# HGRN decays of two heads multiplied with keys and queries in one operation each, every fourth slab

## The chip, the cores and the metric

One NeuronCore of a Trainium2 chip runs the whole kernel. The metric is device microseconds of one execution. An execution of the kernel before takes 491.25 us (median of three, 491.23 to 491.64). Engines are named as the profile names them: PE (matmul), PEld (its weight load), DVE (vector engine), ACT (scalar engine), POOL (GpSimd), SP (the queue that issues most transfers).

## The reference

One decoder layer with three token mixers that read the same normalised input through one wide projection `w_in`. The change touches the third mixer, a gated linear recurrence with 8 heads of 128 channels. Cut to what matters:

```python
def hgrn2_mixer(q, f_logits, inp, lb):
    f = lb + (1.0 - lb) * jax.nn.sigmoid(f_logits)     # forget gate, (B, T, 8, 128)
    logf, k = jnp.log(f), 1.0 - f
    def step(S, xs):                                   # chunks of 64 tokens
        qq, kk, lf, vv = xs
        A = jnp.cumsum(lf, axis=2)
        o_inter = jnp.einsum('bhtd,bhde->bhte', qq * jnp.exp(A), S)
        rel = jnp.where(tri[:, :, None], A[:, :, :, None, :] - A[:, :, None, :, :], -jnp.inf)
        att = jnp.einsum('bhtd,bhsd,bhtsd->bhts', qq, kk, jnp.exp(rel))
        o_intra = jnp.einsum('bhts,bhse->bhte', att, vv)
        ...
        return S, o_inter + o_intra
```

T is 256 tokens, the model width 1024, everything in float32. Each token sees the tokens before it, weighted by query times key times the decay between the two tokens.

## The kernel before, in words

**Slabs.** All large projections are cut into slabs of 256 columns: `w_in` (51 slabs), `w_branch` (12) and `w_out` (4), 67 in a fixed list `SLABS`. The weight of a slab is loaded by SP into `W` (three buffers). ACT rounds it into `WH` (L420, called `hi`), DVE subtracts to get the rest `WL` (L603, called `lo`), and PE multiplies the two halves with the two halves of the input, 48 matmuls a slab (L970, `product(s)`). So PE can't begin `product(s)` before DVE's `lo(s)` is done. The program of each engine is one loop over slabs written out by hand, and engines meet only through semaphores.

**Which slab is which.** 0 to 3 are the forget gates of two heads each (`f`), 4 to 11 alternate between queries (`hq`) and values (`hv`) of two heads, 12 and 13 are `kc` and `vc`, 14 and 15 `vs` and `vw`, 16 is the narrow `gate` slab (48 columns, 24 matmuls), 17 is `q` part 2, 18 to 21 `bv`. This text calls slab number s "slab s".

**The recurrence.** For each pair p of heads (p = 0 to 3), DVE runs prefix sums of the log decays (L624) at slabs 2, 6, 10 and 14. POOL then takes differences of these sums for six block sizes (128, 64, 32, 16, 8, 4) into one of two buffers `QK` (L348, L350, L352), for two heads at once. For pairs 2 and 3 it first waits until PE is done with the scores of the pair two before, since the buffer is the same. ACT applies the exponential to the pair (L433 to L439) at slabs 6, 10, 14, 18. DVE multiplies these decays with the keys `HK` and the queries `HQ`, for one head at a time: six block sizes with one operation on the key half (L648) and one on the query half (L649), each of 128 partitions x 128 elements, and two operations of 128 x 256 for the smallest blocks (L651, L652), 14 in all. Head h is done at slab 7 + 2h. PE then takes the scores of head h in slabs 9 + 2h and 10 + 2h (L995 to L999, `hg_scores`), one half of the tokens (a "unit") in each; DVE picks the valid parts of them with masks (L708 to L716), and PE multiplies with the values one slab later (L1011, L1013, `hg_values`).

**Order on DVE in slab s, for slabs 10 to 25:** masks of the unit whose scores PE took at the start of the slab (`early`), then `lo(s + 1)`, then `mix(s)` (output copy of a head L636, prefix sums, normalisation L639, and at odd slabs from 7 to 21 the 14 multiplications), then `read(s)`, which waits for the end of `product(s)` and copies its result out of PSUM. In slabs 7 and 8 the order is `mix`, `read`, then `lo(s + 2)`: `lo(9)` is behind the multiplications of slab 7.

**Order on PE in slab s:** `mix(s)` (scores of one unit, values of the one before), then `product(s)`.

The semaphore `s_hmul` counts the finished multiplications. PE waits for it before the first scores of a head (L986), and ACT before it overwrites keys with the queries of the attention part (L526).

Of the kernel before, what the change touches and what calls it, by code (L numbers as in the profile page):

```python
# [8 lines left out]
ALU = mybir.AluOpType  # L9
# [14 lines left out]
HG = 8  # L24
# [4 lines left out]
SMALL_K, SMALL_Q = NLV, NLV + 1  # L29
# [50 lines left out]
U0 = 9  # L80
# [8 lines left out]
def trunk(nc, x, small, consts, w_in, cmp_w, pool_w, w_branch, w_out, post_norm, out):  # L89
# [14 lines left out]
    with ctx:  # L104
# [3 lines left out]
        def sem(name):  # L108
            return ctx.enter_context(nc.semaphore(name))
# [33 lines left out]
        HK = R[:, 0, :].rearrange("p (h t) -> p h t", h=HG)  # L143
        HA = R[:, 1, :].rearrange("p (h t) -> p h t", h=HG)
        HQ = R[:, 2, :].rearrange("p (h t) -> p h t", h=HG)
        HV = R[:, 3, :].rearrange("p (i n) -> p i n", i=TT)
        QK = [R[:, 4 + 2 * b:6 + 2 * b, :].rearrange("p a (l h t) -> p (a l) h t", h=2, t=T) for b in range(2)]
# [63 lines left out]
        s_ln, s_hexp, s_hsq, s_hrs = sem("hg_ln"), sem("hg_exp"), sem("hg_sq"), sem("hg_rstd")  # L211
# [5 lines left out]
        s_fk, s_scan, s_hmul, s_hmask = sem("f_done"), sem("hg_scan"), sem("hg_mul"), sem("hg_masked")  # L217
# [21 lines left out]
        def bank(s):  # L239
            return ps[:, s % 2, :]  # L240
# [15 lines left out]
        def query_halves(s):  # L256

            n = SLABS[s][1]
            q = QS[n // 2][:].rearrange("p (m e) t -> p m e t", e=2)[:, 2 * (n % 2):2 * (n % 2) + 2]
            b = bank(s).rearrange("p (m t) -> p m t", m=2)  # L260
            return [(b[64 * e:64 * e + 64], q[64 * e:64 * e + 64, :, e], q[64 - 64 * e:128 - 64 * e, :, e])
                    for e in range(2)]

        def key_halves(s, part):

            a = 0 if SLABS[s][0] == "ks" else 1
            k = KS[:, part, :, a].rearrange("p (m e) t -> p m e t", e=2)
            b = bank(s).rearrange("p (m t) -> p m t", m=2)
            return [(b[64 * e:64 * e + 64], k[64 * e:64 * e + 64, :, e], k[64 - 64 * e:128 - 64 * e, :, e])
                    for e in range(2)]  # L270
# [136 lines left out]
        def _(act):  # L407
# [100 lines left out]
            def read(s):  # L508
                kind, n = SLABS[s][:2]
                if kind not in BY_ACT:  # L510
                    return
                act.wait_ge(s_prod, s + 1)
                if kind == "f":
                    act.activation(OC[:, 2 * n:2 * n + 2, :].rearrange("p c t -> p (c t)"), bank(s),
                                   ACT.Sigmoid).then_inc(s_read_a, 1)
                elif kind == "gate":
                    act.activation(GL[0:GATES, :], bank(s)[0:GATES, 0:T], ACT.Tanh, scale=0.5).then_inc(s_read_a, 1)
                elif kind == "bv":
                    act.wait_ge(s_sub, 4)
                    act.activation(BV[:, 2 * n:2 * n + 2, :].rearrange("p c t -> p (c t)"), bank(s),  # L520
                                   ACT.Copy).then_inc(s_read_a, 1)
                elif kind == "q":
                    if n < 2:
                        act.wait_ge(s_hp, 12)
                    else:
                        act.wait_ge(s_hmul, 4 * (n - 1))  # L526
                    for src, own, other in query_halves(s):
                        last = act.activation(own, src, ACT.Copy)
                    last.then_inc(s_read_a, 1)
                elif kind in ("ks", "kw"):  # L530
                    act.wait_ge(s_hp, NU)
                    for src, own, other in key_halves(s, 0):
                        act.activation(own, src, ACT.Copy)
                        last = act.activation(other, src, ACT.Copy)
                    last.then_inc(s_read_a, 1)
                elif kind in ("silu", "merge"):
                    if s == WHERE[("silu", 0, 2)]:
                        act.wait_ge(s_hn, HG)
                    if s >= WHERE[("silu", 2, 2)]:
                        act.wait_ge(s_read_v, DVE_READS[s - 1] - (0 if SLABS[s - 1][0] == "branch" else 1))  # L540
                    act.activation(TG[:, tslot(s), :], bank(s), ACT.Tanh, scale=0.5).then_inc(s_read_a, 1)  # L541
                else:
                    if n:
                        act.wait_ge(s_read_a, ACT_READS[s - 1])
                    else:
                        act.activation(st_q[:, 0:1], st_eps, ACT.Sqrt)
                    for i in range(TT):
                        last = act.activation(PP[:, i, 0:256], bank(s)[:, 256 * i:256 * i + 256], ACT.Square,
                                              accum_out=st_o[:, i, n:n + 1])
                    last.then_inc(s_read_a, 1)  # L550
# [22 lines left out]
            for s in range(NS - 1):  # L573
                mix(s)
                read(s)
                if s == LAST:
                    merged_hi(3)
                if s + 3 < NS:
                    hi(s + 3)
# [10 lines left out]
        def _(dve):  # L590
# [27 lines left out]
            def mix(s):  # L618
                if s in SCAN_AT:
                    p = SCAN_AT.index(s)  # L620
# [12 lines left out]
                for h in range(HG):  # L633
# [3 lines left out]
                    if s == U0 + 5 + 4 * (h // 2):  # L637
                        dve.wait_ge(s_hrs, h // 2 + 1)
                        dve.scalar_tensor_tensor(out=OC[:, h, :], in0=OC[:, h, :], scalar=st_hn[:, h:h + 1], in1=RS[:, h % 2],  # L639
                                                 op0=ALU.mult, op1=ALU.mult).then_inc(s_hn, 1)  # L640
                for h in range(HG):
                    if s == U0 - 2 + 2 * h:
                        dve.wait_ge(s_hexp, h // 2 + 1)
                        for i, b in enumerate(LEVELS):
                            ev = QK[h // 2 % 2][:, i, h % 2].rearrange("p (n w) -> p n w", w=2 * b)
                            kv = HK[:, h].rearrange("p (n w) -> p n w", w=2 * b)
                            qv = HQ[:, h].rearrange("p (n w) -> p n w", w=2 * b)
                            dve.tensor_tensor(ev[:, :, 0:b], ev[:, :, 0:b], kv[:, :, 0:b], ALU.mult)  # L648
                            dve.tensor_tensor(ev[:, :, b:2 * b], ev[:, :, b:2 * b], qv[:, :, b:2 * b], ALU.mult)  # L649
                        sk, sq_ = QK[h // 2 % 2][:, SMALL_K, h % 2], QK[h // 2 % 2][:, SMALL_Q, h % 2]  # L650
                        dve.tensor_tensor(sk, sk, HK[:, h], ALU.mult)  # L651
                        dve.tensor_tensor(sq_, sq_, HQ[:, h], ALU.mult).then_inc(s_hmul, 1)  # L652
                if s == CK:
                    dve.wait_ge(s_ckh, 1)
                    for half in range(2):
# [26 lines left out]
                if s >= 1 and SLABS[s - 1][0] == "silu":  # L682
                    n, b = SLABS[s - 1][1], SLABS[s - 1][4]
# [214 lines left out]
            for s in range(NS - 1):  # L898

                early(s)  # L900
                if mixing(s - 1):
                    lo(s + 1)
                mix(s)
                read(s)
                if s == LAST:
                    merged_lo(3)
                if s + 2 < NS and not mixing(s):
                    lo(s + 2)
                late(s)

            dve.wait_ge(s_xr, 16)
            n = slice(SLAB * 3, D)
# [12 lines left out]
        def _(pe):  # L925
# [56 lines left out]
            def hg_scores(u):  # L982
                h, i = u // 2, u % 2
                p, hp = h // 2, h % 2
                if i == 0:
                    pe.wait_ge(s_hmul, h + 1)  # L986
                if u >= 2:
                    pe.wait_ge(s_hmask, u - 1)
                b0 = 2 + 2 * (u % 2)
                q = QK[p % 2]  # L990
                for lv in range(1, NLV):
                    b = LEVELS[lv]
                    t = q[:, lv, hp, P * i:P * i + P]
                    up = t.rearrange("p (n w) -> p n w", w=2 * b)[:, :, b:2 * b]
                    pe.matmul(ps[:, b0, 64 * (lv - 1):64 * lv], t, up, start=(lv == 1), stop=False)  # L995
                mm = pe.matmul(ps[:, b0, K_BLOCK:K_BLOCK + P], q[:, SMALL_K, hp, P * i:P * i + P],
                               q[:, SMALL_Q, hp, P * i:P * i + P], start=False, stop=True)
                if i:
                    mm = pe.matmul(ps[:, b0 + 1, 0:P], q[:, 0, hp, 0:P], q[:, 0, hp, P:T], start=True, stop=True)  # L999
                mm.then_inc(s_hp, 1)  # L1000
# [30 lines left out]
            def mix(s):  # L1031
                if 0 <= s - U0 < NU:
                    hg_scores(s - U0)
# [147 lines left out]
def tslot(s):  # L1181

    return s % 2
# [60 lines left out]
```

## Time and profile before

| | kernel before |
|---|---|
| median of three executions | 491.25 us |
| the profiled execution | 491.25 us, of which the span is 489.4 us |
| PE busy | 474.8 us (97%) |
| DVE busy | 359.8 us (74%), 647 instructions |
| ACT busy | 255.9 us (52%) |
| POOL busy | 157.4 us (32%) |
| mean granted clock of PE | 0.999 |

The span is the time from the first to the last recorded activity. Busy time of PE is modelled from pipelined matmuls, so that gaps, not the share, tell where PE waits. A row of the timeline gives the start in us from the span's start, the duration in us, the engine, the line, the operation with its output and inputs, and in brackets how long the engine sat idle before and what released it.

### The profile page before, as it was taken

The page shows a single profiled execution, that of the slowest core. Times are in us where ns is not written, and L with a number is a line of the kernel's source. Part 1 is how long each engine was busy: PE and PEld are TensorE (multiplying, and loading weights), DVE is VectorE, ACT ScalarE, POOL GpSimd, SP SyncE. Part 2 cuts the span into 40 slices and gives each one's busy share as a digit, 9 for nine tenths or more (in the row PEclk, how much of TensorE's full clock was granted, in tenths as well). Part 3 has the DMA queues.
Part 4 walks back from the last instruction along what each step waited for, and adds up shares of the span by engine and source line. Part 5 has one row for each costly group of instructions (what it writes and reads, how often), then busy time and mean ns, then how long its engine had stood idle before and what let it go on. Part 6 is the DMA issues. An engine that isn't in the chain of part 4 may idle for free.

```text
span 489.4 us, 9629 instructions
## 1 busy us (share of the span) xinstructions
PE 474.8 (97%) x3938; PEld 462.8 (95%) x3938; DVE 359.8 (74%) x647; ACT 255.9 (52%) x379; POOL 157.4 (32%) x157
## 2 busy tenths in 40 slices
PE   3999999999999999999999999999999999999995
PEld 3999999999899999999999999999999999999995
DVE  4897999899978775989696755888674357655653
ACT  6966635363484555844366444566554245433541
POOL 1072800702800006992067334546645220000000
PEclk9999999999999999999999999999999999999999
DMA  9965553325525485355537235234435535767502
GB/s 298 322 193 176 173 173 93 98 86 173 173 88 172 137 209 173 97 173 174 171 107 239 87 90 168 88 102 158 130 129 173 174 95 192 232 218 255 173 1 86
DMA packets 77030, 76.43 MB, mean 156 GB/s; under 512 B 6783, under 2 KB 75775, under 8 KB 76987
## 3 DMA queue, kind: packets, MB, share of 16 engines
q1 hardware_dynamic: 76699, 75.64, 49.5%
q8 instruction: 31, 0.51, 0.4%
q10 hardware_dynamic: 288, 0.18, 0.2%
q14 instruction: 12, 0.10, 0.1%
HBM read 74.77 MB, written 1.05 MB: 155 GB/s over the span
## 4 chain that ended last, share of the span: by engine, by line
PE 88%; DVE 9%; DMA 1%; issue 1%; ACT 0%; DVEq 0%
PE ps L970 71%; PE ps L1142 3%; DVE WL L603 3%; PE ps L995 2%; PE ps L1094 2%; PE ps L1083 1%; PE ps L1158 1%; DVE R L648 1%; DVE CP L813 1%; DVE R L649 1%; PE ps L1110 1%; DMA R<-x 1%; DVE PM L716 1%; PE ps L1097 1%; PE ps L1112 1%
## 5 line engine op out<-in xcount | busy, mean ns | idle before, releaser
L970 PE MATMUL ps<-hH,WL 128*128 128x256 f32 x696 | 200.6, 288 | 1.0 <-DVE WL L603 1.0
L970 PE MATMUL ps<-hL,WH 128*128 128x256 f32 x696 | 197.7, 284 | 0.0
L970 PE MATMUL ps<-hH,WH 128*128 128x256 f32 x696 | 197.7, 284 | 0.0
L603 DVE TENSOR_TENSOR WL<-W,WH 128x2048 fp32r<-128x2048 f32 x66 | 152.2, 2307 | 16.1 <-PE ps L970 15.7
L420 ACT ACTIVATE WH<-W 128x2048 fp32r<-128x2048 f32 x66 | 124.6, 1889 | 58.4 <-PE ps L970 58.3
L970 PEld LDWEIGHTS ps<-hH,WL 128*128 128x128 f32 x696 | 132.8, 191 | 2.2 <-DVE WL L603 1.2
L970 PEld LDWEIGHTS ps<-hL,WH 128*128 128x128 f32 x696 | 132.8, 191 | 0.8 <-issue 0.7
L970 PEld LDWEIGHTS ps<-hH,WH 128*128 128x128 f32 x696 | 132.8, 191 | 0.0
L381 POOL TENSOR_SCALAR R<-R,st 128x256 f32<-128x256 f32 x32 | 29.2, 923 | 80.1 <-DVE st L782 80.1
L970 PE MATMUL ps<-bH,WL 128*128 128x256 f32 x192 | 54.9, 286 | 0.0
L970 PE MATMUL ps<-bL,WH 128*128 128x256 f32 x192 | 54.3, 283 | 0.0
L970 PE MATMUL ps<-bH,WH 128*128 128x256 f32 x192 | 54.3, 283 | 0.0
L541 ACT ACTIVATE TG<-ps 128x512 f32<-128x512 f32 x24 | 14.4, 599 | 64.8 <-PE ps L970 64.8
L348 POOL TENSOR_TENSOR R<-R 128x256 f32<-128x256 f32 x24 | 24.1, 1011 | 74.5 <-PE ps L999 49.1
L970 PE MATMUL ps<-WL,hH 128*128 128x256 f32 x160 | 46.0, 287 | 0.9 <-DVE WL L603 0.9
L970 PE MATMUL ps<-WH,hL 128*128 128x256 f32 x160 | 45.3, 283 | 0.0
L970 PE MATMUL ps<-WH,hH 128*128 128x256 f32 x160 | 45.3, 283 | 0.0
L970 PEld LDWEIGHTS ps<-bH,WL 128*128 128x128 f32 x192 | 36.8, 192 | 0.2 <-issue 0.2
L970 PEld LDWEIGHTS ps<-bL,WH 128*128 128x128 f32 x192 | 36.8, 192 | 0.1
L970 PEld LDWEIGHTS ps<-bH,WH 128*128 128x128 f32 x192 | 36.8, 192 | 0.0
L384 POOL TENSOR_SCALAR R<-R,st 128x128 f32<-128x128 f32 x32 | 35.8, 1131 | 0.0
L970 PEld LDWEIGHTS ps<-WL,hH 128*128 128x128 f32 x160 | 30.7, 192 | 1.5 <-DVE WL L603 1.3
(191 smaller groups left out, 756.0 us busy)
## 6 DMA issues: line engine op xcount, KB each, us to landing
W<-w_in SPq DMA_DIRECT2D x49, 1024.0 KB, 5.2
W<-w_branch SPq DMA_DIRECT2D x12, 1024.0 KB, 5.0
W<-w_out SPq DMA_DIRECT2D x4, 1024.0 KB, 5.4
R<-x SPq DMA_DIRECT2D x2, 512.0 KB, 4.6
W<-w_in SPq DMA_DIRECT2D x2, 512.0 KB, 6.7
R<-cmp_w SPq DMA_DIRECT2D x2, 512.0 KB, 8.4
OC<-pool_w SPq DMA_DIRECT2D x4, 256.0 KB, 5.8
R<-x SPq DMA_DIRECT2D x1, 1024.0 KB, 7.2
```

Source lines behind the costliest of these rows:

```text
L348: last = pool.tensor_tensor(dv[:, :, 0:b], edge, av[:, :, 0:b], ALU.subtract)
L381: pool.tensor_scalar(pp[:, 256 * j:256 * j + 256], pp[:, 256 * j:256 * j + 256], w[:, j:j + 1], None, ALU.mult)
L384: last = pool.tensor_scalar(pp[:, 512 + 128 * j:640 + 128 * j], pp[:, 512 + 128 * j:640 + 128 * j], w[:, 2 + j:3 + j], None, ALU.mult)
L420: act.activation(WH[:, s % 3, :, 0:n], W[:, s % 3, :, 0:n], ACT.Copy).then_inc(s_hi, 1)
L541: act.activation(TG[:, tslot(s), :], bank(s), ACT.Tanh, scale=0.5).then_inc(s_read_a, 1)
L603: dve.tensor_tensor(WL[:, s % 2, :, 0:n], W[:, s % 3, :, 0:n], WH[:, s % 3, :, 0:n], ALU.subtract).then_inc(s_lo, 1)
L648: dve.tensor_tensor(ev[:, :, 0:b], ev[:, :, 0:b], kv[:, :, 0:b], ALU.mult)
L649: dve.tensor_tensor(ev[:, :, b:2 * b], ev[:, :, b:2 * b], qv[:, :, b:2 * b], ALU.mult)
L970: mm = pe.matmul(o, l, r, start=(k == 0 and j == 0 and not (split and c)), stop=(k == KC - 1 and j == 2 and not (split and not c)))
L995: pe.matmul(ps[:, b0, 64 * (lv - 1):64 * lv], t, up, start=(lv == 1), stop=False)
L1094: pe.matmul(ps[:, 2, :], queries(h, 1), KS[:, part, g].rearrange("p a t -> p (a t)"), start=(part == 0), stop=(part == 1))
L1142: mm = pe.matmul(ps[64 * hh:64 * hh + 64, 6, at:T], v, p, start=(j == 0), stop=(j == count - 1))
```

## The change

DVE multiplies two heads with one operation each, at slabs 7, 11, 15 and 19, in place of one head at each of slabs 7, 9, 11 ... 21. The operations read and write the same elements; each covers 256 elements per partition where it covered 128, or 512 where it covered 256. There are 4 x 14 = 56 of them where there were 8 x 14 = 112. `s_hmul` counts pairs, and the two waits on it are changed to match.

```diff
@@ scalar, read of "q"
-                        act.wait_ge(s_hmul, 4 * (n - 1))
+                        act.wait_ge(s_hmul, 2 * (n - 1))
@@ vector, mix(s)
-                for h in range(HG):
-                    if s == U0 - 2 + 2 * h:
-                        dve.wait_ge(s_hexp, h // 2 + 1)
+                for p in range(4):
+                    if s == U0 - 2 + 4 * p:
+                        dve.wait_ge(s_hexp, p + 1)
+                        k2, q2 = HK[:, 2 * p:2 * p + 2], HQ[:, 2 * p:2 * p + 2]
                         for i, b in enumerate(LEVELS):
-                            ev = QK[h // 2 % 2][:, i, h % 2].rearrange("p (n w) -> p n w", w=2 * b)
-                            kv = HK[:, h].rearrange("p (n w) -> p n w", w=2 * b)
-                            qv = HQ[:, h].rearrange("p (n w) -> p n w", w=2 * b)
+                            ev = QK[p % 2][:, i].rearrange("p h (n w) -> p (h n) w", w=2 * b)
+                            kv = k2.rearrange("p h (n w) -> p (h n) w", w=2 * b)
+                            qv = q2.rearrange("p h (n w) -> p (h n) w", w=2 * b)
                             dve.tensor_tensor(ev[:, :, 0:b], ev[:, :, 0:b], kv[:, :, 0:b], ALU.mult)
                             dve.tensor_tensor(ev[:, :, b:2 * b], ev[:, :, b:2 * b], qv[:, :, b:2 * b], ALU.mult)
-                        sk, sq_ = QK[h // 2 % 2][:, SMALL_K, h % 2], QK[h // 2 % 2][:, SMALL_Q, h % 2]
-                        dve.tensor_tensor(sk, sk, HK[:, h], ALU.mult)
-                        dve.tensor_tensor(sq_, sq_, HQ[:, h], ALU.mult).then_inc(s_hmul, 1)
+                        sk, sq_ = QK[p % 2][:, SMALL_K], QK[p % 2][:, SMALL_Q]
+                        dve.tensor_tensor(sk, sk, k2, ALU.mult)
+                        dve.tensor_tensor(sq_, sq_, q2, ALU.mult).then_inc(s_hmul, 1)
@@ tensor, hg_scores(u)
-                if i == 0:
-                    pe.wait_ge(s_hmul, h + 1)
+                if i == 0 and hp == 0:
+                    pe.wait_ge(s_hmul, p + 1)
```

In the order of instructions only DVE changes; lines after 640 carry a number one higher in the changed kernel. The first place is DVE at the end of slab 7 and in slab 8: the last multiplications, the copy of `product(7)`, `lo(9)`, the copy of `product(8)`, `lo(10)`. Before:

```order
L648 TENSOR_TENSOR R<-R 128x32x4
L649 TENSOR_TENSOR R<-R 128x32x4
L651 TENSOR_TENSOR R<-R 128x256
L652 TENSOR_TENSOR R<-R 128x256
L800 COPY R<-ps 128x2x256
L603 TENSOR_TENSOR WL<-W,WH 128x2048
L795 COPY R<-ps 128x512
```

With the change:

```order
L649 TENSOR_TENSOR R<-R 128x64x4
L650 TENSOR_TENSOR R<-R 128x64x4
L652 TENSOR_TENSOR R<-R 128x512
L653 TENSOR_TENSOR R<-R 128x512
L801 COPY R<-ps 128x2x256
L603 TENSOR_TENSOR WL<-W,WH 128x2048
L796 COPY R<-ps 128x512
```

The 14 instructions stay where they were ahead of `lo(9)`, and each covers two heads.

The second place is DVE at slab 17, between `lo(18)` and the masks of slab 18 (L708 copies scores). Before, the 14 multiplications of head 5 stand between the output copy L636 and the reading of the `q` slab (L798); here are the last of them:

```order
L649 TENSOR_TENSOR R<-R 128x32x4
L651 TENSOR_TENSOR R<-R 128x256
L652 TENSOR_TENSOR R<-R 128x256
L798 TENSOR_TENSOR QS<-ps,QS 64x2x256 x2
L708 COPY PM<-ps 128x128
```

With the change:

```order
L717 COPY_PREDICATED PM<-K,ps 128x16x4
L603 TENSOR_TENSOR WL<-W,WH 128x2048
L636 COPY OC<-ps 128x256
L799 TENSOR_TENSOR QS<-ps,QS 64x2x256 x2
L709 COPY PM<-ps 128x128
```

Head 5 has moved into the operations of slab 15; slabs 9, 13 and 21 lose theirs in the same way.

## Rows read from the trace of the kernel before

**Rows 1.** The page: busy time of PE and DVE, and the chain that ended last.
```profile
PE 474.8 (97%) x3938; PEld 462.8 (95%) x3938; DVE 359.8 (74%) x647; ACT 255.9 (52%) x379; POOL 157.4 (32%) x157
PE 88%; DVE 9%; DMA 1%; issue 1%; ACT 0%; DVEq 0%
```
**Rows 2.** Waits of PE on DVE: waited for, us in total, times, longest.
```profile
PE ps L970 <- DVE WL L603: 1.9, 3, 1.0
```
**Rows 3.** Timeline of PE: first matmul of the products of slabs 9, 15, 17.
```profile
65.31 0.38 PE L970 MATMUL ps<-WL,hH 128*128 128x256 f32 x1 [0.52 <-DVE WL L603]
...
112.03 0.39 PE L970 MATMUL ps<-WL,hH 128*128 128x256 f32 x1 [0.37 <-DVE WL L603]
...
125.47 0.39 PE L970 MATMUL ps<-hH,WL 128*128 128x256 f32 x1 [1.04 <-DVE WL L603]
```
**Rows 4.** DVE group by shape, both inputs in SBUF: count, busy us, mean ns, idle.
```profile
L686 DVE TENSOR_TENSOR bL<-BR,bH 128x512 fp32r<-128x512 f32 x12 | 8.3, 692 | 0.3
```
**Rows 5.** Timeline of DVE, slab 11: multiplications of head 2 (nothing on POOL).
```profile
80.24 0.30 DVE L709 COPY_PREDICATED PM<-K,ps 128x128 f32<-128x128 uint32 x1 [0.65 <-PE ps L996]
...
84.30 0.28 DVE L648 TENSOR_TENSOR R<-R 128x128 f32<-128x128 f32 x1
...
86.72 0.42 DVE L651 TENSOR_TENSOR R<-R 128x256 f32<-128x256 f32 x1
87.06 0.42 DVE L652 TENSOR_TENSOR R<-R 128x256 f32<-128x256 f32 x1
87.39 0.69 DVE L800 COPY R<-ps 128x512 f32<-128x512 f32 x1
```
**Rows 6.** Timeline of DVE, slab 7 (head 0) and after it.
```profile
54.77 0.70 DVE L648 TENSOR_TENSOR R<-R 128x128 f32<-128x128 f32 x1
55.40 0.72 DVE L649 TENSOR_TENSOR R<-R 128x128 f32<-128x128 f32 x1
...
62.37 0.68 DVE L800 COPY R<-ps 128x512 f32<-128x512 f32 x1
62.97 2.28 DVE L603 TENSOR_TENSOR WL<-W,WH 128x2048 fp32r<-128x2048 f32 x1
```
**Rows 7.** Timeline of POOL at the same time, and later, for pairs 2 and 3.
```profile
55.29 0.67 POOL L350 TENSOR_TENSOR R<-R 128x256 f32<-128x256 f32 x1
...
88.11 0.61 POOL L348 TENSOR_TENSOR R<-R 128x256 f32<-128x256 f32 x1 [27.09 <-PE ps L999]
...
119.75 1.20 POOL L348 TENSOR_TENSOR R<-R 128x256 f32<-128x256 f32 x1 [21.97 <-PE ps L999]
```
**Rows 8.** Timeline of DVE, slabs 12 to 17.
```profile
89.73 2.30 DVE L603 TENSOR_TENSOR WL<-W,WH 128x2048 fp32r<-128x2048 f32 x1
93.98 3.34 DVE L813 TENSOR_TENSOR CP<-ps,V 64x240 f32<-64x240 f32 x8 [1.96 <-PE ps L970]
...
120.06 0.42 DVE L652 TENSOR_TENSOR R<-R 128x256 f32<-128x256 f32 x1
120.39 0.69 DVE L820 COPY VV<-ps 128x512 f32<-128x512 f32 x1
...
122.72 2.69 DVE L603 TENSOR_TENSOR WL<-W,WH 128x2048 fp32r<-128x2048 f32 x1
```
**Rows 9.** Timeline, PE's products of slabs 13 and 21, DVE's L603 for slab 21.
```profile
95.49 0.36 PE L970 MATMUL ps<-hH,WL 128*128 128x256 f32 x1
...
152.18 2.28 DVE L603 TENSOR_TENSOR WL<-W,WH 128x2048 fp32r<-128x2048 f32 x1
...
156.51 0.36 PE L970 MATMUL ps<-hH,WL 128*128 128x256 f32 x1
```
**Rows 10.** Stretches: length, busy time of PE, PEld, DVE, ACT, POOL, granted clock, DMA.
```profile
124.00:126.00 2.00, 0.96 (x8) 0.77 (x8) 1.93 (x4) 0.86 (x1) 2.00 (x2) 1.00 0.00 0
488.00:489.00 1.00, 0.00 (x0) 0.00 (x0) 0.00 (x0) 0.00 (x0) 0.00 (x0) 0.53 0.50 188
```
**Rows 11.** The chain that ended last, in order of time: one product of PE.
```profile
73.11 5.75 PE ps L970 x48
```

## Prediction

> **What bounds the kernel now.** I read the page first: PE is busy for 97% of the span, DVE for 74%, and the chain that ended last runs 88% over PE and 9% over DVE [rows 1]. So the kernel is as long as PE's matmuls plus the gaps between them, and DVE matters only where it makes a gap. The waits of PE name these: three waits on DVE's L603 (`lo`), 1.9 us together [rows 2]. The timeline of PE places them: 0.52 us ahead of `product(9)`, 0.37 ahead of `product(15)`, 1.04 ahead of `product(17)` [rows 3]. All lie where DVE does the multiplications that the change touches. So the saving in DVE's busy time is worth at most these 1.9 us, and any delay of a `lo` past PE's need is paid in full, since PE is never idle long enough to make it up.
>
> **What one pair costs.** Head 2 in slab 11, with nothing on POOL, takes from 84.30 to the next instruction at 87.39: 3.09 us. Twelve steps from 84.30 to 86.72 are 0.20 each; L651 to L652, of 256 elements, is a step of 0.33 to 0.34 at a duration of 0.42 [rows 5]. The step is thus 0.09 under the duration, and an operation of 512 elements, which lasts 0.69 [rows 4], has a step of 0.60. A pair is 12 x 0.335 + 2 x 0.60 = 5.22 us. Per pair DVE saves 2 x 3.09 - 5.22 = 0.96 us, 3.8 us over the kernel. But the work is bunched: slabs 7, 11, 15 and 19 get 5.22 - 3.09 = 2.13 us more, and slabs 9, 13, 17 and 21 lose 3.09 or more.
>
> **Slab 7, +2.15 us.** Here POOL works on pair 1, and head 0 takes from 54.77 to 62.37, not 3.09 us; its first step is 0.63, about as long as one of POOL's instructions beside it, 0.67 [rows 6, 7]. The two engines take turns: one DVE operation between two of POOL's. An operation of 256 elements adds its own 0.135 to its turn (0.335 - 0.20) since the DVE part of a turn is what POOL waits for. Twelve times 0.135 and twice 0.265 is 2.15. From below, an operation could fit the turn it has now: nine operations contend, so 3 x 0.135 + 2 x 0.265 = 0.95 would be left. I take 2.15: in rows 5 the time grows with the elements, and nothing in a turn is shown empty. `lo(9)` stands right behind and would end at 65.25 (62.97 + 2.28 [rows 6]) + 2.15 = 67.40. PE has no other work: its scores of unit 0 wait too (for `s_hmul`, until about 64.5) but end by 66. `product(9)` starts at 67.46 instead of 65.31, and all of PE is 2.15 late.
>
> **Slab 9, nothing back.** Head 1's 3.09 us vanish from DVE, but nobody waited for it there: PE is the late one.
>
> **Slabs 11 to 15, -0.37 us.** DVE last waits for PE at 80.24 [rows 5], so it is 2.15 late too, and the pair runs from 86.45 to 91.67, 2.13 later still. POOL starts pair 2 when PE is done with unit 3, at 88.11 + 2.15 = 90.26 [rows 7], so the last two multiplications and `lo(13)` meet it. One turn of POOL is about 0.47 (an estimate: the step of 0.63 less 0.16 for DVE's 128 elements). Bounds for the two multiplications: 0 to 0.95; `lo(13)`: 0 to 0.41 (2.69 against 2.28 [rows 6, 8]). I take 0.47 and 0.20, as in the nearest row: at 119.75 POOL came into two running DVE operations and was let in only after the second, its first instruction lasting 1.20, not 0.61 [rows 7, 8]. `lo(13)` then ends at 92.03 + 2.15 + 2.13 + 0.67 = 96.98; PE wants it at 95.49 + 2.15 = 97.64 [rows 8, 9]. No wait, with 0.66 to spare. DVE's next block, which stood at 93.98 [rows 8], now begins at 96.8. From here DVE was without idle time until `lo(17)` and stays so. It drops head 3's 3.09 us in slab 13, so it is 0.26 early by the clock of before (2.82 - 3.08). `lo(15)` is done at 111.7, PE is ready at 111.66 (112.03 less its wait) + 2.15 = 113.81: the wait of 0.37 is gone, PE is 1.78 late.
>
> **Slabs 15 to 17, +0.56 us.** The multiplications ended at 120.39 [rows 8]; with 0.26 less and 2.13 more it is 122.26. POOL begins pair 3 at 119.75 + 1.78 = 121.53 [rows 7], again inside them: +0.47 (0 to 0.95). From there to the end of `lo(17)` before is 5.02 us (120.39 to 125.41 [rows 8]), with POOL in the way then as now. 122.73 + 5.02 + 0.06 = 127.81 for the start of `product(17)`, which was 125.47 [rows 3]: PE is 2.34 late. It would be ready at 124.43 (125.47 less its wait) + 1.78 = 126.21, so its wait is 1.60.
>
> A rule of the Trainium skill bears on this turn-taking. The page "SBUF — State Buffer", section "Who interferes with whom", says that a DVE instruction with two SBUF inputs and a GpSimd instruction that reads SBUF exclude each other, and that whichever issues first holds the shared port for the whole instruction. Rows 6 and 7 at slab 7 agree, and the row at 119.75 does not: that POOL instruction is older than the DVE one at 120.06, which went first. By the rule both late multiplications of both pairs would wait, about 0.96 us more than my sum.
>
> **Slabs 17 to 21, +0.15 us.** Head 5 leaves slab 17 and head 7 slab 21; no wait of PE followed either. In slab 19 the pair costs 2.13 more with no POOL about. `lo(21)` ended at 154.46 and would end at 156.59 on the old clock, PE wants it at 156.51 [rows 9]: a new wait of 0.15 with the step from DVE to PE of 0.06 [rows 3, 6].
>
> **The sum.** 2.15 - 0.37 + 0.56 + 0.15 = 2.49 us. The profiled execution took 491.25 us, which is also the median of the runs shown; its span of 489.4 and the 1.85 around it move together. 491.25 + 2.5 = 493.75. With no lock waits at all in slabs 11 to 17 (less 0.94, 0.20 and 0.41) it is 492.2, with all of them (0.96 and 0.2 more) 494.9: the forecast's own range.
>
> **Rivals.**
> DVE keeps the port. The row at 119.75 shows a waiting POOL passed over by two DVE operations of 256 elements each, just the size that slab 7 now has; against it stand the steps of slab 7, where a waiting POOL always came between (of 128 elements). If DVE ran through from 55.3, the pair would end at 60.5, 1.87 earlier than head 0 does now; `lo(9)` ends at 63.4, the 0.52 wait is gone, the 0.37 too, and with no late turns `product(17)` starts at about 124.2. Minus 1.25, plus 0.15 to 0.25: about 490.2. This is the way in which the change isn't slower; it decides from one DVE operation following another while POOL waits.
>
> The pair's operation fits its turn. Slab 7 costs 0.95 instead of 2.15, and the rest follows as above: 492.5, or 491.5 with no late turns. For it: a turn of 0.63 with only 0.20 of DVE step in it. Against it: POOL's instructions alone last 0.61 [rows 7], so a turn is POOL's work and little more, and DVE's comes on top.
>
> PE's clock falls. PE would wait twice around slab 9 (1.2 us, then 1.5, with twelve small matmuls between) and 1.6 in slab 17. The granted clock stayed at 1.00 through the wait of 1.04 and fell only after the last matmul, to a mean of 0.53 in the last stretch, between its levels of 2.4 and 1.2 GHz [rows 10]. One product takes 5.75 [rows 11] and at the lower level would take about 5.75 more, an estimate: 499.5.
>
> The scores of both heads now wait for the pair. In slab 9 only, where `lo(9)` is later anyway; so it costs nothing by itself.
>
> **How the numbers follow.** A measurement of this kernel tells about 0.2% (0.98 us) from no change. Chances: the forecast 0.70 (of it 0.67 slower by more than 0.2%, 0.03 within); the kept port 0.12 (0.07 faster, 0.05 within); the fitting turn 0.14 (0.10 slower, 0.04 within); the clock 0.04, slower. Together faster 0.07, within 0.12, slower 0.81. The range reaches from 491.7, inside the fitting turn, to 494.9, and leaves out the kept port, the clock and the forecast's tails, 0.2 together.
>
> **What would show it.** In the profile after: 14 operations at slab 7 with steps near 0.76 while POOL runs and an end near 64.5; waits of PE on L603 of about 2.7 in two parts with `s_hmul` at slab 9, none at slab 15, 1.6 at slab 17, under 0.3 at slab 21; every later product late by the sum of them less 1.9. It would be wrong if the multiplications of slab 7 ended before 62.4, if `lo(13)` came after PE's need (then slab 13 has a wait of its own), or if a granted clock below 1.00 stood anywhere before the last product.

## The result and the profile after

The changed kernel takes 495.22 us (median of five executions, 493.08 to 495.75) against 491.25 us before: a ratio of 1.0071 with a 95% interval of 1.0052 to 1.009. It is slower, by 4.0 us by the medians and by 3.5 us by the means (494.86 against 491.38), which the ratio compares. The forecast was 2.5 us slower, with a range up to 494.9: the median lies 0.3 us above it, the mean just inside. The profiled execution took 495.75 us with a span of 493.9 us. The mean granted clock of PE is 0.992 to 0.994 in four of the five executions and 0.997 in the one at 493.08 us; in the kernel before it is between 0.997 and 1.0.

The page of the profile after: busy time of each engine, granted clock of PE in 40 slices, and the chain that ended last. They answer to [rows 1].

```profile
PE 477.6 (97%) x3938; PEld 465.8 (94%) x3938; DVE 354.7 (72%) x591; ACT 255.8 (52%) x379; POOL 158.1 (32%) x157
PEclk9999979999999999999999999999999999999999
PE 85%; DVE 12%; issue 1%; DMA 1%; ACT 0%; DVEq 0%
```

DVE has 56 instructions fewer and is busy for 5.1 us less, more than the 3.8 us of shorter steps, since fewer operations wait for POOL (before, some of head 5 did, at slab 17). One slice has a lower granted clock: the sixth, where slab 9 lies. DVE's share of the chain that ended last went up from 9% to 12%, but that share doesn't measure the loss: in run e1 below it is 12% too, and nothing is lost, in e2 it is 9% with most of the loss.

The waits of PE on DVE, as in [rows 2], and the timeline of PE at slabs 9, 15, 17 and 21, as in [rows 3, 9]:

```profile
PE ps L971 <- DVE WL L603: 2.4, 2, 1.2
PE ps L996 <- DVE R L653: 1.2, 1, 1.2
```
```profile
64.67 1.33 PE L996 MATMUL ps<-R 128*128 128x64 f32 x10 [1.19 <-DVE R L653]
65.83 0.44 PE L997 MATMUL ps<-R 128*128 128x128 f32 x2
67.47 0.58 PE L971 MATMUL ps<-WL,hH 128*128 128x256 f32 x1 [1.20 <-DVE WL L603]
67.85 0.42 PE L971 MATMUL ps<-WH,hL 128*128 128x256 f32 x1
68.06 0.42 PE L971 MATMUL ps<-WH,hH 128*128 128x256 f32 x1
...
75.80 1.23 PE L996 MATMUL ps<-R 128*128 128x64 f32 x10
...
115.92 0.39 PE L1014 MATMUL ps<-PM,R 128*128 128x128 f32 x2
116.06 0.36 PE L971 MATMUL ps<-WL,hH 128*128 128x256 f32 x1
...
129.66 0.39 PE L971 MATMUL ps<-hH,WL 128*128 128x256 f32 x1 [1.22 <-DVE WL L603]
...
160.87 0.39 PE L971 MATMUL ps<-hH,WL 128*128 128x256 f32 x1
```

`product(9)` starts at 67.47 instead of 65.31: 2.16 us late. Its matmuls are then 0.21 apart (67.85 to 68.06), where a product of 48 in 5.75 us [rows 11] is 0.12 a matmul, and it lasts until the scores at 75.80. The same stretches with the granted clock (columns as in [rows 10]):

```profile
64.00:67.40 3.40, 1.60 (x12) 1.41 (x12) 3.40 (x5) 1.49 (x1) 0.00 (x0) 0.84 0.01 2
67.40:73.00 5.60, 5.53 (x26) 5.53 (x27) 4.17 (x9) 0.00 (x0) 0.00 (x0) 0.50 0.80 254
73.00:76.00 3.00, 3.00 (x27) 3.00 (x26) 0.00 (x0) 0.00 (x0) 0.00 (x0) 0.98 0.66 227
```

PE idled for 1.19 us, ran twelve small matmuls, idled for 1.20 us, and the clock was granted at 0.50, the lower of its two levels (1.2 GHz), for most of `product(9)`. The page "TensorE: Matmul & The Clock Gate" of the Trainium skill says, in "Part 1: The HAM clock gate", that PE's clock is held to one of two levels by how busy PE has been; the 0.50 and 1.00 of these rows agree.

DVE at slabs 7 and 11 and POOL at slabs 7, 11 and 15, as in [rows 5 to 8]:

```profile
54.81 0.84 DVE L649 TENSOR_TENSOR R<-R 128x256 f32<-128x256 f32 x1
55.57 0.85 DVE L650 TENSOR_TENSOR R<-R 128x256 f32<-128x256 f32 x1
...
64.54 0.68 DVE L801 COPY R<-ps 128x512 f32<-128x512 f32 x1
65.14 2.27 DVE L603 TENSOR_TENSOR WL<-W,WH 128x2048 fp32r<-128x2048 f32 x1
...
84.88 0.30 DVE L710 COPY_PREDICATED PM<-K,ps 128x128 f32<-128x128 uint32 x1 [0.65 <-PE ps L997]
...
88.95 0.41 DVE L649 TENSOR_TENSOR R<-R 128x256 f32<-128x256 f32 x1
...
92.63 0.42 DVE L650 TENSOR_TENSOR R<-R 128x256 f32<-128x256 f32 x1
92.97 0.68 DVE L652 TENSOR_TENSOR R<-R 128x512 f32<-128x512 f32 x1
93.57 0.68 DVE L653 TENSOR_TENSOR R<-R 128x512 f32<-128x512 f32 x1
94.17 0.68 DVE L801 COPY R<-ps 128x512 f32<-128x512 f32 x1
...
96.48 2.71 DVE L603 TENSOR_TENSOR WL<-W,WH 128x2048 fp32r<-128x2048 f32 x1
```
```profile
52.65 2.72 POOL L348 TENSOR_TENSOR R<-R 128x256 f32<-128x256 f32 x1
55.33 0.81 POOL L350 TENSOR_TENSOR R<-R 128x256 f32<-128x256 f32 x1
...
92.76 1.97 POOL L348 TENSOR_TENSOR R<-R 128x256 f32<-128x256 f32 x1 [30.63 <-PE ps L1000]
...
123.77 1.38 POOL L348 TENSOR_TENSOR R<-R 128x256 f32<-128x256 f32 x1 [19.97 <-PE ps L1000]
```

In slab 7 a POOL instruction was already waiting (52.65, let in only after `lo(8)`). The operations step by 0.76 at first and by up to 0.87 later, taking turns with POOL, and the copy that follows the multiplications starts at 64.54, 2.17 later than before. In slab 11 the pair takes 5.22 us (88.95 to 94.17) as if POOL were not there: POOL came at 92.76 and waited until the last multiplication was done.

**Where the time went.** Late against before, by the first matmul of each product: +2.16 at slab 9, and 8.33 us for `product(9)` (67.47 to 75.80) where 5.86 is usual (run e3 below), so +2.47. At slab 15, 116.06 against 112.03, +4.03: the wait there is gone, worth 0.60. At slab 17, +4.19, at slab 21, +4.36. The span is 4.5 longer; where the last 0.14 arises is not shown.

### The profile page after: what moved, and what is told of

Its sections match the earlier page's. It is cut to its first block, busy times and chain, and to the rows that moved or that the text cites. A ratio compares the mean times of both kernels' runs of the same rounds, so it can differ in the third digit from the quotient of the medians.

```text
span 493.9 us, 9569 instructions
## 1 busy us (share of the span) xinstructions
PE 477.6 (97%) x3938; PEld 465.8 (94%) x3938; DVE 354.7 (72%) x591; ACT 255.8 (52%) x379; POOL 158.1 (32%) x157
## 4 chain that ended last, share of the span: by engine, by line
PE 85%; DVE 12%; issue 1%; DMA 1%; ACT 0%; DVEq 0%
PE ps L971 69%; DVE WL L603 4%; PE ps L1143 3%; PE ps L996 2%; DVE R L649 2%; DVE R L650 2%; PE ps L1095 2%; PE ps L1084 1%; PE ps L1159 1%; DVE PM L717 1%; DVE CP L814 1%; PE ps L1111 1%; DMA R<-x 1%; PE ps L1098 1%; PE ps L1167 1%
## 5 line engine op out<-in xcount | busy, mean ns | idle before, releaser
L603 DVE TENSOR_TENSOR WL<-W,WH 128x2048 fp32r<-128x2048 f32 x66 | 152.6, 2312 | 16.8 <-PE ps L971 16.5
L348 POOL TENSOR_TENSOR R<-R 128x256 f32<-128x256 f32 x24 | 26.0, 1091 | 76.0 <-PE ps L1000 50.6
L971 PE MATMUL ps<-WL,hH 128*128 128x256 f32 x160 | 47.2, 295 | 1.2 <-DVE WL L603 1.2
L971 PE MATMUL ps<-WH,hL 128*128 128x256 f32 x160 | 46.4, 290 | 0.0
L971 PE MATMUL ps<-WH,hH 128*128 128x256 f32 x160 | 46.3, 289 | 0.0
L384 POOL TENSOR_SCALAR R<-R,st 128x128 f32<-128x128 f32 x32 | 34.0, 1075 | 0.0
L971 PEld LDWEIGHTS ps<-WL,hH 128*128 128x128 f32 x160 | 31.9, 199 | 1.6 <-DVE WL L603 1.4
```

What stands on the lines that cost most here:

```text
L348: last = pool.tensor_tensor(dv[:, :, 0:b], edge, av[:, :, 0:b], ALU.subtract)
L384: last = pool.tensor_scalar(pp[:, 512 + 128 * j:640 + 128 * j], pp[:, 512 + 128 * j:640 + 128 * j], w[:, 2 + j:3 + j], None, ALU.mult)
L603: dve.tensor_tensor(WL[:, s % 2, :, 0:n], W[:, s % 3, :, 0:n], WH[:, s % 3, :, 0:n], ALU.subtract).then_inc(s_lo, 1)
L971: mm = pe.matmul(o, l, r, start=(k == 0 and j == 0 and not (split and c)), stop=(k == KC - 1 and j == 2 and not (split and not c)))
```

## Experiments

Each was compared with executions of the kernel before on the same chip; their median is between 491.38 and 491.45 us. The theory at this point: slab 7 makes the whole loss, half of it as a late `lo(9)` and half as the fall of PE's clock that follows. The rivals: the bunching of the other three pairs, or a clock that falls for another reason.

**e1: pair 0 single.** `MULS` lists (slab, first head, number of heads) for DVE's multiplications.

```diff
+MULS = ((7, 0, 1), (9, 1, 1), (11, 2, 2), (15, 4, 2), (19, 6, 2))
```

> Heads 0 and 1 are multiplied one at a time (slabs 7 and 9, as before), pairs 1 to 3 in one operation each. Theory (the loss is made in slab 7: lo(9) comes 2.15 us late, PE idles twice around slab 9, and its clock then falls): no new wait in slab 9, the 0.52 us one stays, granted clock 1.00 throughout, the wait at slab 15 gone, the one at slab 17 about as before; 490.9 to 491.1 us. Rival (the bunching of pairs 1 to 3 with their late lo costs most of it): 492 us or more, with a wait at slab 17 above 1.5 us.

Measured: 490.97 us, ratio 0.9992 (0.9983 to 1.0); the granted clock is 1.00 in every stretch of the timeline from 55 to 484. PE's waits in its timeline:

```profile
65.27 0.39 PE L973 MATMUL ps<-WL,hH 128*128 128x256 f32 x1 [0.51 <-DVE WL L604]
...
124.99 0.39 PE L973 MATMUL ps<-hH,WL 128*128 128x256 f32 x1 [1.22 <-DVE WL L604]
```

Three pairs in one operation each cost nothing; `product(17)` starts 0.48 earlier than before [rows 3]. The rival of the late pairs falls.

**e2: only pair 0 together.**

```diff
+MULS = ((7, 0, 2), (11, 2, 1), (13, 3, 1), (15, 4, 1), (17, 5, 1), (19, 6, 1), (21, 7, 1))
```

> Only heads 0 and 1 are multiplied together at slab 7, the other six heads one at a time as before. Theory (slab 7 makes the loss): the two waits of 1.2 us at slab 9 and the fall of the clock as in the changed kernel, then the waits at slabs 15 and 17 as before; 493.4 us without any fall of the clock to 496.0 with all of it. Rival (pairs 1 to 3 make the loss): 491.3 to 492.

Measured: 494.96 us (493.26 to 495.77), ratio 1.0063 (1.0048 to 1.0079). In its stretch of slab 9 the clock falls too, for a shorter time:

```profile
67.40:73.00 5.60, 5.27 (x32) 5.27 (x33) 4.42 (x9) 0.00 (x0) 0.00 (x0) 0.70 0.78 240
```

One quarter of the change alone makes the kernel 3.5 us slower, where the whole makes it 4.0. The spread between executions, 2.5 us, is that of the changed kernel; in e1 it is 0.8. The likely reason is that executions differ in how much of `product(9)` runs at the lower clock: the two fastest here have a mean granted clock of 0.997, the other four 0.992 to 0.994. Only one execution of each kernel has a trace.

**e3: PE kept at work in slab 9.** The result of the added matmuls isn't read.

```diff
+def fill(n):
+    for _ in range(n):
+        pe.matmul(ps[:, 7, 0:T], hH[:, 0, 0:P], hH[:, 1, :], start=True, stop=True)
...
 def hg_scores(u):
     h, i = u // 2, u % 2
+    if u == 0:
+        fill(10)
...
     if 0 <= s - U0 < NU:
         hg_scores(s - U0)
+    if s == U0:
+        fill(10)
```

> The changed kernel, with 20 more matmuls on PE whose result nobody reads: 10 ahead of the scores of unit 0 and 10 behind them, 0.12 us each, where PE waited 1.19 and 1.20 us. Theory (PE's clock falls because it idles around slab 9, and costs about 2.5 us beside the wait): granted clock 1.00 in the product of slab 9, which lasts 5.8 instead of 8.5 us; 493.1 us, with runs close together. Rival (the clock falls for another reason, or its fall is hidden by the later waits): the time stays at 494.5 to 495.8.

Measured: 493.07 us (493.0 to 493.52), ratio 1.0035 (1.0023 to 1.0047). Its stretch and timeline of PE in slab 9:

```profile
67.40:73.00 5.60, 5.59 (x47) 5.39 (x46) 4.32 (x9) 0.00 (x0) 0.00 (x0) 1.00 0.78 248
```
```profile
66.18 1.43 PE L985 MATMUL ps<-hH 128*128 128x256 f32 x10
67.62 0.39 PE L971 MATMUL ps<-WL,hH 128*128 128x256 f32 x1
...
73.48 1.23 PE L1002 MATMUL ps<-R 128*128 128x64 f32 x10
...
127.34 0.39 PE L971 MATMUL ps<-hH,WL 128*128 128x256 f32 x1 [1.22 <-DVE WL L603]
```

`product(9)` is as late as in the changed kernel, but lasts 5.86 us (67.62 to 73.48) at a clock of 1.00. Twenty useless matmuls make the kernel 2.15 us faster (495.22 to 493.07). So the idling of PE is what lets the clock fall, and the whole change without the fall costs about 1.6 us (493.07 against 491.45). The one execution of the changed kernel at 493.08 us fits a run without the fall.

**e4: POOL comes when DVE has just begun.** The next question is why the multiplications took turns with POOL in slab 7 and not in slabs 11 and 15.

```diff
 pool.wait_ge(s_scan, p + 1)
+if p == 1:
+    pool.wait_ge(s_lo, 9)
```

> The changed kernel, with POOL's differences for pair 1 held back until lo(8) is done, so that POOL comes when DVE has just begun the 14 multiplications of slab 7. Theory (a POOL instruction that comes into a row of DVE operations with two SBUF inputs waits for the whole row, as at slabs 11 and 15 of the changed kernel): the multiplications take 5.2 us and end at 60.0, POOL's first instruction lasts over 5 us, no wait of PE at slab 9, granted clock 1.00; 490.2 us. Rival (the two take turns whenever both have work, as in slab 7 of the changed kernel): they end at about 64.5 again, 493 to 496.

Measured: 495.91 us, ratio 1.0092 (1.0079 to 1.0105). DVE's first two operations and POOL's first:

```profile
54.75 0.42 DVE L651 TENSOR_TENSOR R<-R 128x256 f32<-128x256 f32 x1
55.09 0.84 DVE L652 TENSOR_TENSOR R<-R 128x256 f32<-128x256 f32 x1
```
```profile
54.97 0.67 POOL L350 TENSOR_TENSOR R<-R 128x256 f32<-128x256 f32 x1 [14.85 <-issue]
```

The theory of the row falls here: POOL came behind the first operation and was let in after it, and the next twelve took turns. In the changed kernel nine operations meet POOL; here the copy behind the multiplications starts at 65.74, 1.20 later. PE now idles once for 2.45 us in place of twice for 1.2, and its clock falls as well:

```profile
65.87 2.39 PE L998 MATMUL ps<-R 128*128 128x64 f32 x10 [2.45 <-DVE R L655]
```

The ten matmuls of the scores, 1.23 us in the kernel before, take 2.39, and the granted clock from 67.40 to 73.00 is 0.52. `product(9)` starts at 68.67, with no wait shown ahead of it, and ends 0.49 later than in the changed kernel (76.29 against 75.80).

**e5: POOL after the multiplications.**

```diff
 pool.wait_ge(s_scan, p + 1)
+if p == 1:
+    pool.wait_ge(s_hmul, 1)
```

> The changed kernel, with POOL's differences for pair 1 held back until the multiplications of slab 7 are done (60.0), so that the two don't meet there. Theory (the loss is the meeting of the doubled operations with POOL in slab 7): multiplications in 5.2 us, no wait of PE at slabs 9 and 15, about 1.4 us at slab 17, clock 1.00; 490.2 us, below the kernel before. Rival (POOL's late start moves the wait to the exponential of pair 1 at slab 10 and to slab 11): 491.5 us or more.

Measured: 490.35 us, ratio 0.9979 (0.997 to 0.9988). The theory holds: the copy behind the multiplications starts at 59.99, and one wait of PE is left of those on `lo`:

```profile
59.99 0.69 DVE L803 COPY R<-ps 128x512 f32<-128x512 f32 x1
```
```profile
124.23 0.38 PE L973 MATMUL ps<-hH,WL 128*128 128x256 f32 x1 [1.23 <-DVE WL L605]
```

**e6: the same edit on the kernel before.**

> The kernel before (one head at a time) with POOL's differences for pair 1 held back until head 0 is multiplied. It tells how much of the gain of the run above comes from the place of POOL's work alone. Theory: the 0.52 us wait at slab 9 goes (0.7 us with the pipelining of PE), the waits at slabs 15 and 17 stay; 490.5 us. If the doubled operations themselves were worth their 3.8 us of DVE time, this kernel would be over 1 us behind the run above.

Measured: 490.65 us, ratio 0.9984 (0.9975 to 0.9993). Of the 1.0 us that e5 gains, 0.7 is the place of POOL's work; the doubled operations add 0.3. That is the wait at slab 15, which only e6 has (0.41), less what e5 pays more at slabs 17 (1.23 against 1.04) and 21. The rest of their 3.8 us of DVE time is where nobody waits.

**e7: e5, and the normalisation of heads 0 and 1 behind `lo(17)`.**

```diff
-if s == U0 + 5 + 4 * (h // 2):
+if s == (16 if h < 2 else U0 + 5 + 4 * (h // 2)):
```

> The kernel with POOL's pair 1 after the multiplications of slab 7 (run e5), and DVE's normalisation of heads 0 and 1 (L639, 0.8 us) moved from slab 14 to slab 16, behind lo(17). Theory (from slab 12 to lo(17) DVE has no idle time, and the one wait of PE that is left there, 1.2 us at slab 17, is the length of DVE's chain): that wait shrinks by 0.8 us to about 0.4, 489.6 us. Rival (the chain also waits for POOL or PE, so what is taken out of it comes back as waiting): 490.2 to 490.4 as without it.

Measured: 489.51 us, ratio 0.9961 (0.9947 to 0.9974), faster than both kernels. Its `product(17)`:

```profile
123.40 0.39 PE L973 MATMUL ps<-hH,WL 128*128 128x256 f32 x1 [0.46 <-DVE WL L605]
```

0.83 us earlier than in e5, the 0.8 us of the two operations that left DVE's chain. So over this stretch nothing but that chain sets the wait.

**e8: POOL comes into the middle of the row.** The sixth multiplication of slab 7 signals `s_mid`.

```diff
 pool.wait_ge(s_scan, p + 1)
+if p == 1:
+    pool.wait_ge(s_mid, 1)
...
+if p == 0 and i == 2:
+    last.then_inc(s_mid, 1)
```

> The changed kernel, with POOL's pair 1 started by the sixth of the 14 multiplications of slab 7, so that POOL comes into the middle of the row. Theory (a POOL instruction that comes into a row already running is passed over until the row ends, as at slabs 11 and 15 of the changed kernel): its first instruction lasts about 3 us, the multiplications end at 60.0, no wait at slab 9, 490.2 us. Rival (POOL is let in after one or two operations and then takes turns, as in the run where it came at the first operation): the multiplications end at 61.5 to 62.5, 490.5 to 492 us.

Measured: 490.41 us, ratio 0.9978 (0.9969 to 0.9987). POOL's first instruction and the last multiplication:

```profile
56.99 3.56 POOL L351 TENSOR_TENSOR R<-R 128x256 f32<-128x256 f32 x1 [16.86 <-issue]
```
```profile
59.38 0.69 DVE L658 TENSOR_TENSOR R<-R 128x512 f32<-128x512 f32 x1
```

POOL was passed over until the row ended: the theory of e4 holds for a row that has been running and fails for one that has just begun. What in the row's first operation makes the difference isn't settled. One thing is visible: that operation is the one with a wait of its own, on the exponential; that this is the reason is not shown. The kernel before has a second case of turns, at slab 17: POOL comes at 127.03, inside `lo(18)`, and lasts 2.71 us, until after DVE has begun the copy out of PSUM ahead of head 5's multiplications (129.14); then three of these (129.81 to 131.18) last 0.70 to 1.18 us in place of 0.28. So in both kernels turns are seen where POOL was waiting before the row began.

## Why the prediction was right or wrong

- **Bound and place: right.** The loss was forecast as a late `lo(9)` from the doubled operations of slab 7. e2 makes 3.5 of the 4.0 us with that part alone, e1 none without it.
- **Slab 7, +2.15 us: right.** Steps of 0.76, the copy at 64.54 and `product(9)` at 67.47 were forecast as near 0.76, about 64.5 and 67.46. The rival that the longer operation fits the turn it had falls.
- **Slabs 11 to 15, -0.37 us: mis-sized.** The lock waits of the multiplications in slabs 11 and 15 were taken as 0.47 each and were 0 (5.22 us, end at 94.17); `lo(13)` lost 0.43 (2.71 against 2.28) instead of 0.20 and was still in time. The wait of 0.37 at slab 15 was worth 0.60: back to back, the product starts 0.14 behind the start of the matmuls before it (115.92 to 116.06), while idle time is counted only from their modelled end. This wait cost 0.23 more than its row says.
- **Slabs 15 to 17, +0.56 us: mis-sized.** PE became only 0.16 later here, and the wait grew from 1.04 to 1.22, not to 1.60. The fall of the clock is not why: the wait is 1.22 in e3 too, since DVE itself waits for PE at slab 11 (84.88) and is late with it. The lock waits are: in e3 `product(17)` starts at 127.34 against the forecast 127.81, and the forecast less the two lock waits (0.94), plus the rest of `lo(13)` (0.23) and what the filling matmuls overshoot (0.15), gives 127.25.
- **Slab 21, +0.15 us: right**, 0.17 by the two starts. No row names the wait, as idle time is counted from the modelled end.
- **PE's clock: the step that failed.** The sum put it at nothing; it stood as a rival at a chance of 0.04 and a price of a whole product, 5.75 us. The sign that the prediction named against itself, a granted clock below 1.00 ahead of the last product, came. By times and mean granted clocks the fall happened in most executions; it cost 2.47 us in the profiled one and, as it seems, nothing in the fastest. The argument was that the clock had stayed at 1.00 through one wait of 1.04 us; that says nothing of two waits of 1.2 us with twelve small matmuls between. With the lock waits set right the forecast is 493.04 (493.75 - 0.94 + 0.23), near what e3 measured (493.07); the other 2.15 us of the median are the clock. That the forecast came as near as it did is in part luck: locks that were too dear and a clock that was left out pull in opposite directions.
- **The kept port**, the rival on the other side, describes how DVE and POOL meet in slabs 11 and 15 and in e8, but not in slab 7, where POOL was there first. e5 and e8, which remove the turns in slab 7, come to 490.35 and 490.41; the rival was priced at 490.2.
- **The rule of the shared port.** The Trainium skill ("SBUF — State Buffer", "Who interferes with whom") lets whichever instruction issues first hold the port. In e8 seven DVE operations that start after 56.99 (at a step of 0.34, up to the one at 59.38) went ahead of the POOL instruction that starts there, as the trace times the two. The measurement decides: in a running row, issue order does not settle it.

## What to carry to other kernels

Merging small operations of an engine that is not the bottleneck saves busy time that nobody waits for, and bunches work ahead of the one thing that is waited for; look at what stands right behind the merged work, here `lo(9)`. Two operations that fight for a port are cheaper moved apart than made fewer: a wait of one line gained 0.7 us on the kernel before (e6), and taking work that isn't needed yet out of DVE's chain ahead of `lo(17)` gained 0.8 on e5 (e7). Price a new wait of the matmul engine twice, once as the wait and once as the clock that may fall behind it; useless matmuls in the gap tell the two apart.

## What the runs showed of the hardware

- Two idle stretches of 1.19 and 1.20 us with twelve small matmuls between brought the granted clock to 0.50 for most of the next product, 2.47 us lost. Behind one idle stretch of 2.45 us it fell too (e4), while with one of 1.0 to 1.2 us at slab 17 it stayed at 1.00 in every profiled execution here. By the times it doesn't fall in every execution: the changed kernel ranges over 2.7 us, e3 over 0.5.
- A POOL instruction with SBUF inputs that meets DVE operations with two SBUF inputs either takes turns with them (about 0.76 a turn for 256 elements, 0.63 for 128), seen where it was waiting ahead of the row or came at its first operation (e4), or waits out the rest of the row, seen where it came later (3.56 us in e8, 1.97 in slab 11). Once turns have begun they go on until one of the two has no more work.
